# A two-layer encoder trunk on eight cores: layer-norm rows finished in f32 and bf16, and turned by a transposing DMA

**Profile.** One profiled execution on the slowest core, in us unless ns is written; L12 is line 12 of the kernel. 1 busy time (PEld: TensorE's weight loads), 2 busy tenths in 40 slices (PEclk: granted clock), 3 DMA queues, 4 the chain that ended last, 5 costly groups with the idle time before them and its releaser, 6 DMA issues.

```text
span 3379.2 us, 56676 instructions; the slowest of 8 cores (3356.7 to 3379.2 us)
## 1 busy us (share of the span) xinstructions
PE 3270.8 (97%) x18000; PEld 1458.6 (43%) x18000; DVE 2031.9 (60%) x3244; ACT 1508.9 (45%) x2322; POOL 1208.8 (36%) x965
## 2 busy tenths in 40 slices
PE   7999989989999999998999999998999999999998
PEld 3444434434444444443444444433444444444443
DVE  4666654637547556463567666767475575674665
ACT  4767643414224234242777777773242232332321
POOL 5555523415234334240000000001364463562655
PEclk9999999999999999999999999999999999999999
DMA  9799898788697797594244444446553553553552
GB/s 169 166 177 206 183 220 245 211 215 222 188 232 214 196 234 222 168 238 179 107 155 170 171 153 146 150 163 215 205 206 128 190 215 119 190 205 129 192 179 91
DMA packets 109071, 622.18 MB, mean 184 GB/s; under 512 B 12432, under 2 KB 16784, under 8 KB 60304
## 3 DMA queue, kind: packets, MB, share of 16 engines
q1 hardware_dynamic: 101616, 551.27, 48.3%
q0 software_dynamic: 7168, 67.29, 15.1%
HBM read 590.89 MB, written 144.18 MB: 218 GB/s over the span
## 4 chain that ended last, share of the span: by engine, by line
PE 86%; DMA 3%; ACT 2%; issue 2%; DVE 2%; SPq 2%; POOL 1%; DVEq 0%; ACTq 0%; POOLq 0%
PE psb L332 36%; PE psb L522 17%; PE psb L340 9%; PE psb L544 6%; PE psb L556 3%; PE psb L571 3%; DMA ring<-wc 2%; PE psb L683 2%; PE psb L446 2%; PE psb L500 2%; PE psb L669 1%; PE psb L353 1%; PE psb L641 1%; PE psb L646 1%; PE psb L675 1%
## 5 line engine op out<-in xcount | busy, mean ns | idle before, releaser
L332 PE MATMUL psb<-xb,ring 128*128 128x512 bf16 x6368 | 1400.6, 382 | 38.2 <-DMA ring<-wc 19.3
L332 PEld LDWEIGHTS psb<-xb,ring 128*128 128x128 bf16 x6368 | 623.2, 98 | 795.9 <-issue 65.9
L847 ACT ACTIVATE cb<-psb,zero,vec 128x512 f32<-128x512 f32 x352 | 273.4, 777 | 1131.7 <-PE psb L332 1130.7
L522 PE MATMUL psb<-ring,gbuf 128*128 128x512 bf16 x2640 | 574.4, 380 | 10.2 <-DMA ring<-wc 10.2
L1289 POOL TENSOR_TENSOR rs<-mv,epst 128x1 f32<-128x1 f32 x128 | 38.4, 300 | 1440.4 <-DVE mv L963 1440.4
L955 DVE TENSOR_TENSOR R<-R,psb 128x512 f32<-128x512 f32 x192 | 126.9, 680 | 486.5 <-PE psb L522 459.4
L522 PEld LDWEIGHTS psb<-ring,gbuf 128*128 128x128 bf16 x2640 | 258.6, 98 | 323.7 <-issue 13.9
L910 ACT ACTIVATE Pt<-psb,zero 128x1024 bf16<-128x1024 f32 (+3 forms) x312 | 328.9, 1076 | 98.3 <-PE psb L646 87.2
L1048 DVE SCALAR_TENSOR_TENSOR cb<-psb,vec,cb 128x511 f32<-128x511 f32 x352 | 263.8, 749 | 86.8 <-ACT gh L851 53.3
L1148 DVE TENSOR_TENSOR Pt<-Pt,Bt 128x1024 bf16<-128x1024 bf16 (+3 forms) x312 | 208.4, 669 | 153.0 <-ACT Pt L910 151.4
L839 ACT ACTIVATE ge<-cb,vec 128x512 f32<-128x512 f32 x352 | 253.0, 719 | 93.3 <-DVE cb L1051 92.8
(11 more groups left out here) (129 smaller groups left out, 3537.6 us busy)
## 6 DMA issues: line engine op xcount, KB each, us to landing
ring<-wc SPq DMA_DIRECT2D x304, 1024.0 KB, 6.7
res<-R SPq DMA_DIRECT2D x96, 512.0 KB, 4.9
R<-res SPq DMA_DIRECT2D x96, 512.0 KB, 6.6
wc<-wsrc POOLq DMA_DIRECT2D x46, 1024.0 KB, 15.5
xt<-xts SPq DMA_DIRECT2D x24, 1024.0 KB, 25.2
xb<-xt SPq DMA_DIRECT2D x24, 1024.0 KB, 10.4
ring<-wc SPq DMA_DIRECT2D x32, 768.0 KB, 14.4
R<-xN SPq DMA_DIRECT2D x32, 512.0 KB, 9.5
```

Of the source, the lines that this page charges most:

```text
L332: i = pe.matmul(ps[b], lhsT=w[:, kc * 512 + col:kc * 512 + col + 128], rhs=src[:, kc, :], start=kc == 0, stop=kc == 7)
L522: i = pe.matmul(ps[bs[tb]], lhsT=gbuf[:, j, tb * 128:tb * 128 + 128], rhs=slot(L)[:, j8 * 512:j8 * 512 + 512], start=j == 0, stop=j == NFF ...
L847: act.activation(out=cb[j % 3][:, :], in_=ps[b], func=AF.Identity, bias=zero[:, :], scale=vcol(dw, 2 * NFF + j)).then_inc(*c_act.up((s, t, ...
```

**Starting point.**

| | before |
|---|---|
| the profiled execution's own time | 3380.71 us |
| span of the slowest core | 3379.2 us (cores 3356.7 to 3379.2) |
| granted TensorE clock, all cores | 0.990 to 0.993 |
| TensorE busy | 3270.8 us, 97% |
| VectorE, ScalarE, GpSimd busy | 2031.9, 1508.9, 1208.8 us |
| chain that ended last, TensorE's share | 86% |
| DMA | 622.18 MB, mean 184 GB/s |
| 24 stores `xt<-xts`, 24 loads `xb<-xt`, 1 MB each, issue to landing | 25.2, 10.4 us |

**Computes.**

```python
x = layer_norm(DEEPNORM_ALPHA * x + mix, ln_mix_g[i], ln_mix_b[i])      # after A, after C
ffn = conv_ffn(x, ffn_w_up[i], ffn_dw_w[i], ffn_dw_b[i], ffn_w_down[i])
gate = jax.nn.sigmoid(x @ ple_w_gate[i] + ple_b_gate[i])
ple = gate * (p[i] @ ple_w_proj[i])
x = layer_norm(DEEPNORM_ALPHA * x + ffn + ple, ln_ffn_g[i], ln_ffn_b[i])  # after B, after D
```

**Modification.** A layer norm now finishes the row with gain and bias in two VectorE passes over `R` in f32 and copies the result to `zn` in bf16 (by ScalarE in A, else by VectorE). Both go to HBM as rows, `R` to `res` and `zn` to `zrow`. The next pass loads its input from `zrow` by a DMA that transposes. TensorE's transposes, ScalarE's copies and `xts` are gone. The residual is multiplied by alpha alone, by GpSimd in B and D, within the addition in A and C. The steps of the norm are spread one by one between the FFN's feature blocks, and the order of loads and stores between passes, and when GpSimd converts weights, is another.

```diff
-    xt = nc.dram_tensor("xt", [NT * 128, 8 * T], BF16).ap()
+    zrow = nc.dram_tensor("zrow", [SC, D], BF16).ap()
...
-            def turn(s, t, q, pool):
...
-                        i = pe.transpose(dst[:, k2 * 512 + tb * 128:k2 * 512 + tb * 128 + 128],
-                                         zn[tb][:, kc * 128:kc * 128 + 128], ident[:, :])
...
-            def turned(s, t, q):
...
+            def z_center(s, t, tb):
+
+                dve.wait_ge(*lgb_land.at(s))
+                dve.wait_ge(*bn_dve.at((s, t, tb, "v")))
+                dve.scalar_tensor_tensor(out=R[tb][:, :], in0=R[tb][:, :], scalar=mv[tb][:, 0:1], in1=lg[:, :], op0=ALU.subtract,
+                                         op1=ALU.mult).then_inc(*zh_dve.up((s, t, tb, "g")))
+
+            def z_scale(s, t, tb):
+
+                dve.wait_ge(*rs_pool.at((s, t, tb)))
+                dve.wait_ge(*zh_dve.at((s, t, tb, "g")))
+                dve.scalar_tensor_tensor(out=R[tb][:, :], in0=R[tb][:, :], scalar=rs[tb][:, :], in1=lb[:, :], op0=ALU.mult,
+                                         op1=ALU.add).then_inc(*zh_dve.up((s, t, tb)))
+
+            def z_copy(s, t, tb):
...
+                dve.tensor_copy(out=zn[tb][:, :], in_=R[tb][:, :]).then_inc(*zn_dve.up((s, t, tb)))
...
+            def z_step(s, t, k):
+
+                (z_center, z_scale, z_copy)[k % 3 if s != "D" else k % 2](s, t, k // (3 if s != "D" else 2))
...
-                    if t and s == "B" and 1 <= j <= 4:
-                        z_norm(s, t - 1, j - 1)
+                    if t and 1 <= j <= (12 if s == "B" else 8):
+                        z_step(s, t - 1, j - 1)
...
-                sp.wait_ge(*xt_back.at(n - NT))
-                sp.dma_start(out=xb[n % 2][:, :, :], in_=xt[t * 128:(t + 1) * 128, :].rearrange("p (k n) -> p k n", k=8)).then_inc(
-                    *xb_land[n % 2].up(n, 16))
...
+                for tb in range(4):
+                    sp.wait_ge(*z_back[tb].at((PHASES[PHASES.index(s) - 1], t)))
+                sp.dma_start_transpose(out=xb[n % 2][:, :, :], in_=zrow[t * T:(t + 1) * T, :]).then_inc(*xb_land[n % 2].up(n, 16))
...
+                sp.dma_start(out=zrow[tok(t, tb), :], in_=zn[tb][:, :]).then_inc(*z_back[tb].up((s, t), 16))
...
+                for tb in range(4):
+                    pool.wait_ge(*r_land[tb].at((s, t)))
+                    pool.tensor_tensor(out=R[tb][:, :], in0=R[tb][:, :], in1=alpha_t[:, :], op=ALU.mult).then_inc(*ra_pool.up((s, t, tb)))
```

More of the change, by code:

```diff
@@ L138, in build @@
     zn = [alloc("zn%d" % i, [D], BF16) for i in range(4)]
-    xts = alloc("xts", [8, T], BF16)
-    ag = alloc("ag", [D], F32)
-    ab = alloc("ab", [D], F32)
+    lg = alloc("lg", [D], F32)
+    lb = alloc("lb", [D], F32)
+    alpha_t = alloc("alpha_t", [D], F32)
     vec = alloc("vec", [NV], F32)
@@ L213, in build @@
     tok = lambda t, b: slice(t * T + b * 128, t * T + b * 128 + 128)
-    rows_by_dve = lambda s, t: s in "AC" or (s, t) == ("B", NT - 1)
+    copied_by_act = lambda s, t: s == "A" and t < NT - 1
     R8 = (0, 1, 2, 3, 4, 5, 6, 7)
@@ L245, in build @@
         r_back = [C("r_back%d" % i) for i in range(4)]
-        xt_back = C("xt_back")
-        agb_land = C("agb_land")
-        fin_land = C("fin_land")
+        z_back = [C("z_back%d" % i) for i in range(4)]
+        lgb_land = C("lgb_land")
         wg_land = C("wg_land")
@@ L473, in ffn @@
                     release(L, (s, t, "v", blk * 2 + 1))
-                    if t and s == "B" and 3 <= blk < 7:
-                        turn(s, t - 1, blk - 3, R8)
                     if t == 0 and s == "B" and blk == 2:
                         wout(NT - 1, R8)
[L478 to L490, removed]
+                    if t == 0 and s == "D" and blk == 4:
+                        for h in range(2):
+                            L = acquire(W_O + h)
+                            for tb in range(4):
+                                token_group(("C", NT - 1, "z", tb, h), R8, ao[1], tb, slot(L))
+                            release(L, ("C", NT - 1, "z", 3, h))
                 if t == 0:
@@ L577, in o_group @@
                     release(LC[W_O + h], ("C", t, "z", 3, h))
[L579 to L582, removed]
             def fill(t, p):
@@ L606, in fill @@
                     yield from v_group(vt, vh, vb)
[L607 to L610, removed]
                 if p == 0 and t > 1:
@@ L745, in prog_act @@
         def prog_act(act):
-            def turned(s, t, q):
[L747 to L763, removed]
+            def z_copy(s, t, tb):
+                act.wait_ge(*zh_dve.at((s, t, tb)))
+                if t:
+                    act.wait_ge(*z_back[tb].at((s, t - 1)))
+                act.activation(out=zn[tb][:, :], in_=R[tb][:, :], func=AF.Identity, bias=zero[:, :]).then_inc(*zn_act.up((s, t, tb)))
             def conv_stats(t):
@@ L859, in ffn @@
                         gelu(j)
[L860 to L867, removed]
                 gelu(NFF - 1)
@@ L919, in attention @@
                             take_v(t + 1, 0, p - 4)
[L920 to L923, removed]
             act.wait_ge(*set_dve.at("set"))
@@ L1023, in mixer0 @@
                 if t:
-                    z_block_major("A", t - 1)
+                    for tb in range(4):
+                        for h in range(2):
+                            z_half("A", t - 1, tb, h)
+                            z_moments("A", t - 1, tb, h)
+                        if tb:
+                            z_center("A", t - 1, tb - 1)
+                        if tb > 1:
+                            z_scale("A", t - 1, tb - 2)
+                    z_center("A", t - 1, 3)
+                    z_scale("A", t - 1, 2)
                 for j in range(4):
+                    if t and j == 1:
+                        z_scale("A", t - 1, 3)
                     b, n = B.of(("cv", t, j))
@@ L1066, in ffn @@
                         z_moments(s, t - 1, j, 1)
[L1067 to L1070, removed]
+                    if t == 0 and s == "D" and j < 6:
+                        z_step("C", NT - 2, 6 + j)
                     if j and not (t == 0 and j - 1 == OUT_AT[s]):
@@ L1074, in ffn @@
                         product(j)
-                    if t and s == "B" and 1 <= j <= 4:
-                        z_norm(s, t - 1, j - 1)
+                    if t and 1 <= j <= (12 if s == "B" else 8):
+                        z_step(s, t - 1, j - 1)
                     if t == 0 and s == "B" and j == 5:
-                        z_block_major("A", NT - 1)
+                        for tb in range(4):
+                            for h in range(2):
+                                z_half("A", NT - 1, tb, h)
+                                z_moments("A", NT - 1, tb, h)
+                    if t == 0 and s == "B" and 6 <= j < 18:
+                        z_step("A", NT - 1, j - 6)
                     if t == 0 and s == "D" and j == OUT_AT[s]:
@@ L1083, in ffn @@
                                 z_moments("C", NT - 1, tb, h)
-                                if h and tb:
-                                    z_norm("C", NT - 1, tb - 1)
-                        z_norm("C", NT - 1, 3)
+                    if t == 0 and s == "D" and 10 <= j < 22:
+                        z_step("C", NT - 1, j - 10)
                     if t == 0 and j == 18:
@@ L1119, in ffn @@
                             z_moments(s, t, tb, h)
+                            if tb and h == 0:
+                                z_center(s, t, tb - 1)
+                                z_scale(s, t, tb - 1)
                     return
@@ L1151, in attention @@
                             z_norm("C", t - 2, p + 2)
-                        if i == 0 and t == 0 and p < 2:
-                            z_norm("B", NT - 1, 2 * p)
-                            z_norm("B", NT - 1, 2 * p + 1)
-                        if i == 3 and t and 1 <= p < 5:
-                            residual(t - 1, p - 1)
+                        if i == 3 and t == 0 and p < 4:
+                            z_norm("B", NT - 1, p)
                         if i == 0 and t and p >= 6:
@@ L1212, in finish_block @@
                 t = NT - 1
+                z_center("D", t, tb)
+                dve.wait_ge(*zh_dve.at(("D", t, tb, "g")))
                 dve.wait_ge(*rs_pool.at(("D", t, tb)))
-                dve.tensor_scalar(out=R[tb][:, :], in0=R[tb][:, :], scalar1=mv[tb][:, 0:1], scalar2=rs[tb][:, :],
-                                  op0=ALU.subtract, op1=ALU.mult).then_inc(*fin_dve.up((tb, "n")))
-                dve.wait_ge(*fin_land.at("gb"))
-                dve.wait_ge(*fin_dve.at((tb, "n")))
-                dve.tensor_tensor(out=R[tb][:, :], in0=R[tb][:, :], in1=gfin[:, :], op=ALU.mult).then_inc(*fin_dve.up((tb, "g")))
-                dve.wait_ge(*fin_dve.at((tb, "g")))
-                dve.tensor_tensor(out=R[tb][:, :], in0=R[tb][:, :], in1=bfin[:, :], op=ALU.add).then_inc(*fin_dve.up((tb, "b")))
+                for h in range(2):
```

(171 more changed lines are left out.)

114 lines of the change are left out of this document (20 added, 94 removed).

**Estimate beforehand.** TensorE, busy 97% of the span, was taken to bound the kernel. Turning (43 us) and joints (15 us) save 58 us, VectorE costs 16 us: net 42 us off 3381, predicted 3340 us, range 3290 to 3450.

**Outcome.** Run time went up by 3.8%.

The change made the kernel slower: the ratio of the times is 1.0379, with a 95% interval of 1.0346 to 1.0412 (after: median 3516.45 us, 3510.24 to 3523.07). A program on eight cores is disturbed in some of its executions, and the median of before, 3431.09 us, holds such runs; the ratio and all that follows leave them out, and the undisturbed executions of before lie at 3381 to 3392 us.

A forecast was written before the change was run, and what follows sets the result against it.

The forecast's parts named there:

- What it adds lies mostly on VectorE: In the FFN, VectorE's block grows from 2.65 to 3.87 us against TensorE's 3.45; charged 1 us a pass, 16 us.
- the same in bytes: Pass input, turned while it moves: transfers keep their bytes; a load at up to five times its price still fits.
- The strongest other way: Turning by DMA costs 48 us a load, eight overrun by some 22 us each, about 3510 us; slower by over 2%: 0.22.
- the 22 that were free: Second pass, DMA engines 83% busy: 22 us of a 133 us FFN pass is free for dearer loads.
- The 43 us of turning: TensorE's chain: a turned quarter costs 0.45 us; 24 passes of four quarters cost 43 us, all of which goes.
- The 15 us at the joints: Saved waits: the 13.12 us scale-row load between third and fourth pass, and part of GpSimd's normalising at the end.
- charged 16 us: FFN passes: VectorE falls some 5 us behind over twelve blocks, mostly absorbed by eight banks; 1 us a pass charged.
- the 42 us of gain: Whole kernel: the forecast net saving, 42 us off 3381 us.

**Why the prediction was wrong.**

Forecast was 3340 us, measured 3516; the gains of the sum mostly came, and the loss came from where no term stood.

**The main cause, shown.** In the first pass the loads of the next tile's residual rows went out together with GpSimd's weight conversions and just behind its casting load of the next input, instead of 5 us ahead of both, because each block's store was now followed by the store of a bf16 copy that ScalarE made behind the convolution's statistics. They landed after 44 us instead of 8, in a loop that closes once a tile, and tiles took 73 to 75 us instead of 53. With the copy made earlier, by VectorE, and the same conversions, three of a tile's four loads landed in 6 to 17 us; the fourth still took some 40, but is needed last. The waits for rows fell from 61.4 to 5.8 us, and the kernel from 3516 to about 3465 us. Swapping one store ahead of these loads in the kernel before, with nothing of the change, lengthened the first pass from 427 to 485 us and the kernel by 1.35%; there the loads took 26 to 34 us behind most pairs of conversions and 40 to 42 behind three, so it adds to the price that the change converts three weights in each of four tiles, where before converted two in three of these. A second load met the same fate: the first piece of the bias table, issued behind 1 MB of scale rows, cost one wait of 32 us; with the first conversions issued some 23 us later as well, the kernel took about 3430 us.

**"What it adds lies mostly on VectorE", and transfers "the same in bytes".** This is the step that failed. I counted bytes and engine time, looked at the DMA only in the second pass, and put the order of transfers in the first pass at nothing. What the change moved was the order of issue on two queues; a load's time went up fivefold with no byte added to it. The fact was in the listing: the store of the copy stands ahead of the loads and waits for ScalarE.

**The strongest other way, transposing at twelve times a plain load, was the wrong one.** The transposing load took 10.3 us for 1 MB, the plain one before 10.4; with plain loads in their place the changed kernel's ratio to before stayed at 1.038. That its 3510 us lies next to the measured 3516 is chance. Its sum doesn't close either: 48 us less the 22 that were free leaves 26 us a load, not 22, and 3548 us by the forecast.

**The 43 us of turning.** The forecast took 0.45 us off for each quarter that TensorE no longer turns. Right in mechanism: in steady FFN tiles of the second pass the gaps are gone and a tile fell from 133.0 to 131.2 us. From the first to the last down-projection of that pass the slowest core took 928.5 instead of 943.7 us; the joint ahead of it lost 8.7 of these 15.2 us. In the first pass and in attention the gain was covered by new waits.

**The 15 us at the joints.** The forecast took them off for a load of scale rows between attention and the last pass and for GpSimd's normalising at the end. The size came, its split did not: the slowest core took 14.4 us less from the last scores to the end (the others 8 to 13), all of it before the first down-projection (132.6 to 118.2 us). The tiles of the last pass took 131.2 us in both kernels, and the end gave nothing: 49.0 us from the start of the last down-projection in both.

**VectorE in the FFN passes, charged 16 us.** Too much, but not nothing. The 2-wide addition of each feature block fell from 471 to 223 ns while GpSimd's busy time fell from 1209 to 695 us (that the one made the other is not shown), and five of the seven steps from tile to tile in the second pass, and all in the last, show no loss. The other two took 137.7 and 134.7 us instead of 131.2, 10 us together. There the chain goes through the steps of the norm, the store of the bf16 rows, 8.7 us in which the issue of the transposing load held the queue, and the load of residual rows behind it. With plain loads in place of the transposing ones the second of the two took 3 us less; the rest is not taken apart.

**VectorE in attention, not charged.** Three norm passes, 3.3 us, stood ahead of the copy of the next keys, and TensorE waited 46 us for these copies, 28 times, against 8.4 us before. With the norm behind the copy, attention fell from 736 to 694 us, and the kernel from about 3430 to 3387.

**What stays open.** The copy on VectorE, the first conversions later and attention's norm behind the key copy take off the 129 us between after and before, and no more: the 42 us of gain that were forecast are still missing. About as much is lost in the first pass, which is still some 39 us longer than before (466.8 against 427.5 us with the first two of these moves), 5.6 us a tile. In the traces TensorE waits there 22 us for GpSimd's pooling, 13 us for VectorE's and 8 us for ScalarE's part of the convolution, against 10.5 us for all causes before. That this comes from the longer norm ahead of them on VectorE is argued, not tried.

**What to carry to other kernels.**

When a change puts a store, a copy or a wait ahead of a load on an in-order queue, find out which other queue's transfers it now starts behind, stage by stage; bytes and busy shares don't show it, issue times of the two queues side by side do. Look for loops that close once a tile, load, compute, store, next load: what a landing there comes later than it is needed is paid every time round (here the block needed second paid, the one needed last had room for 40 us). And longer work on an engine that is idle half the time still costs if it stands ahead of an operation that frees a buffer for the bottleneck; move it behind that operation first.

**What the runs showed of the hardware.**

- With GpSimd's casting transfers under way, the hardware queue got as many packets as they (48 and 48 in 10 us) but 5.7% of the engines' time against 92.3%: 512 KB took 44 us instead of 8. Loads that started 1.8 and 1.4 us ahead of the first cast landed in 6.2 and 7.6 us, one 0.8 us ahead of it in 15.5, one 1.5 us behind it in 39.6; one 0.8 us behind three casts took 36.6 us, and one 8 us ahead of these but 4 us behind another cast took 44 us.
- A DMA that turned 512 rows of 1024 bf16 values from HBM landed after 10.3 us (median of 24), a plain load of the same bytes after 8.2 us; its issue held SyncE's queue for a median of 6.5 us, against 0.4 us for the plain loads of before.
- TensorE stood 14.9 us for rows in the first pass, up to 268.9 us; from 257 to 273 us the granted clock was 0.50, the 1.2 GHz of its two levels of 1.2 and 2.4 GHz. The 16 matmuls behind that wait took 5.92 us, the next 3.56, so the wait cost more than its length.
